# A hybrid decoder block on eight cores: softmax weights stored in three parts, an early place for the last weight load, strip transfers issued by SyncE, and a reordered norm

### Which function is being tuned?

```python
h = h + 0.5 * swiglu(rmsnorm(h, norm_ffn1), ...)       # D_FF = 2816
u = rmsnorm(h, norm_mix)
(gq, gk, gv, gr, glr, dq, dk_, dv_, iq, ik, iw, ga, gb) = split_in(u @ w_in)
y_a = gla_mixer(...)                                   # chunked gated linear attention, 4 heads
y_b = dsa_mixer(dq, dk_, dv_, iq, ik, iw, rel_bias)    # 8 heads; an indexer picks 128 keys for each query
merged = sigmoid(ga) * (y_a @ w_up_a) + sigmoid(gb) * (y_b @ w_up_b)
h = h + merged @ w_out
h = h + 0.5 * swiglu(rmsnorm(h, norm_ffn2), ...)
return rmsnorm(h, norm_final)[:, N_META:]
```

### Which lines change?

It has seven parts. (1) `pT` becomes three tensors of 4 KB in each partition, one for each round of `weighted`, each read as one run of 256 columns. (2) The first two of them, free after the second round, are a new place `parts`; `fd5` takes it, and SP issues it ahead of `f1g0`. `h2s`, `x2T` and `fs` move to other addresses. (3) The four strip transfers are issued by SP behind the stream, not by ACT. (4) POOL makes `wl` of the chunk `G_MISC + 2` only when DVE has added the last square, and copies `hown` behind it, not ahead. (5) DVE makes the last low half `xl` ahead of the addition of the last but one square, and PE multiplies the first feature tile of chunk `G_MISC + 1` ahead of `norm_sum`. (6) `few_sums` and `spread_few` come one feature tile later. (7) 36 warm-ups in place of 30; a semaphore of a memset goes.

```diff
-WARMUP = 30
+WARMUP = 36
...
 LATE = {"gla": LOAD["dv1"], "bias": LOAD["ub0"], "rows": LOAD["ub1"], "tokens": LOAD["f1g0"],
-        "values": LOAD["f0g0"]}
+        "values": LOAD["f0g0"], "parts": LOAD["fd5"]}
...
-        pT = put("pT", [P, len(CHUNKS) - 1, ROWS])
+        pT = [put(f"pT{i}", [P, len(CHUNKS) - 1, PART]) for i in range(3)]
         P1 = put.here()
...
+                     "parts": (s["zt_mm"], 2 * KT)}
...
-            for name in LOADS[EARLY:]:
+            sp.wait_ge(s["line_st"], 16)
+            sp.wait_ge(s["act_lo"], FT)
+            for t in range(TILES):
+                sp.dma_start(strip[:, t, :], bass.AP(bias_line, t * (AH // TILES) * LINE + OWN - 1,
+                                                     [[LINE, AH // TILES], [-1, OWN], [1, NT]])).then_inc(s["strip_in"], 16)
+            for name in LOADS[EARLY:-1]:
+                if LOAD[name] == LATE["tokens"]:
+                    own(LOADS[-1])
                 own(name)
...
             for g in range(SPLIT, G_END):
+                if g == G_MISC + 2:
+                    pool.wait_ge(s["ss_acc"], 2 * KT - 1)
                 lo(g)
-                if g == G_MISC + 1:
+                if g == G_MISC + 2:
                     pool.wait_ge(s["evac"], G_MISC)
                     pool.tensor_copy(hown[:, :, :], hT[:, :, OWN0:NT]).then_inc(s["hown_ok"], 1)
...
-            act.wait_ge(s["act_lo"], FT)
-            act.wait_ge(s["line_st"], 16)
-            for t in range(TILES):
-                act.dma_start(strip[:, t, :], bass.AP(bias_line, t * (AH // TILES) * LINE + OWN - 1,
-                                                      [[LINE, AH // TILES], [-1, OWN], [1, NT]])).then_inc(s["strip_in"], 16)
             act.activation(rms2[:, :], eps[:, :], ACT.Sqrt)
...
-                    chunk_mm(2, KT, xh, xl, None, range(0, 2))
+                    chunk_mm(2, KT, xh, xl, None, range(0, 3))
                     few_sums()
-                    chunk_mm(2, KT, xh, xl, None, range(2, 5))
+                    chunk_mm(2, KT, xh, xl, None, range(3, 6))
                     spread_few()
-                    chunk_mm(2, KT, xh, xl, None, range(5, KT))
+                    chunk_mm(2, KT, xh, xl, None, range(6, KT))
...
             chunk_mm(G_MISC, KT, xh, xl, (s["x_lo"], KT))
+            chunk_mm(G_MISC + 1, KT, xh, xl, None, range(0, 1))
             norm_sum()
-            chunk_mm(G_MISC + 1, KT, xh, xl)
+            chunk_mm(G_MISC + 1, KT, xh, xl, None, range(1, KT))
...
                     if last and m:
                         x_low(m - 1, V_MIX, 1)
-                        add_square(m - 1)
+                        if m < KT - 1:
+                            add_square(m - 1)
             x_low(KT - 1, V_MIX, 1)
+            add_square(KT - 2)
             add_square(KT - 1)
```

More of the change, by code:

```diff
@@ L254, in build @@
         put = region(P0, Z0)
-        pT = put("pT", [P, len(CHUNKS) - 1, ROWS])
+        pT = [put(f"pT{i}", [P, len(CHUNKS) - 1, PART]) for i in range(3)]
         P1 = put.here()
-        put = region(P0, P1)
+        P2 = P0 + 2 * (P1 - P0) // 3
+        x2T = region(R1 + 4 * FT * OWN, Z1)("x2T", [P, KT, OWN])
+        put = region(R2 + 4 * NL * GH * OWN + 4 * BANK)
         h2s = put("h2s", [P, KT, OWN])
-        x2T = put("x2T", [P, KT, OWN])
-        fs = [put(f"fs{i}", [P, BANK]) for i in range(2)]
+        fs = [put("fs0", [P, BANK]), region(R2 + 4 * BANK)("fs1", [P, BANK])]
+        put = region(P2, P1)
         fa = [put(f"fa{i}", [P, BANK]) for i in range(2)]
@@ L318, in build @@
         for n, start, end in (("bias", P1, arena_bytes), ("rows", H0, A0), ("gla", C0, P0), ("tokens", A1, R1),
-                              ("values", Z1, R2)):
+                              ("values", Z1, R2), ("parts", P0, P2)):
             late[n] = region(start, end)(f"late_{n}", [P, min(RCOLS, (end - start) // 4)])
@@ L327, in build @@
         names = """vecs_in consts2 biases w_hi w_lo w_used evac x_hi x_lo squared ss_acc ss_sum rms_ok
-            few_ok spread rstd_ok eps_ok lvl_cast ones_ok anew zh_ok wz_ok mz_ok ukeep_ok um_ok prm_ok ul_ok prm_in pl_ok gnorm_in
+            few_ok spread rstd_ok lvl_cast ones_ok anew zh_ok wz_ok mz_ok ukeep_ok um_ok prm_ok ul_ok prm_in pl_ok gnorm_in
             sig gated gated2 act_hi act_lo line_mm line_ok line_st strip_in uown_g uown_ok u_ok hown_ok iw_mm iw_ok
@@ L345, in build @@
         late_free = {"bias": (s["lm_ok"], TILES), "gla": (s["lg_first"], 1), "rows": (s["pt_mm"], TILES + 2),
-                     "tokens": (s["zt_mm"], 3 * KT), "values": (s["ring_used"], plain.index("gv1") + 1)}
+                     "tokens": (s["zt_mm"], 3 * KT), "values": (s["ring_used"], plain.index("gv1") + 1),
+                     "parts": (s["zt_mm"], 2 * KT)}
         def ring_free(name):
@@ L503, in _ @@
             hi(SPLIT)
-            act.wait_ge(s["eps_ok"], 1)
+            act.wait_ge(s["w_lo"], 1)
             act.activation(rms2[:, :], eps[:, :], ACT.Sqrt)
@@ L643, in weights_T @@
                 act.wait_ge(s["pt_mm"], i + 1)
-                act.activation(pT[:, :, tile * P:(tile + 1) * P], pb[:, bank, :].rearrange("p (c n) -> p c n", n=P),
+                part, o2 = (1 + tile % 2, tile // 2 * P) if tile < TILES else (0, (tile - TILES) * P)
+                act.activation(pT[part][:, :, o2:o2 + P], pb[:, bank, :].rearrange("p (c n) -> p c n", n=P),
                                ACT.Copy).then_inc(s["pt_ok"], 1)
@@ L1028, in _, with weighted @@
             own_part(GATE_BANKS[2], "gb1", lambda k: ukeep[:, k - KT // 2, :], BANK, 1)
-            def weighted(m, bank, rows, out):
+            def weighted(m, bank, part, rows, out):
                 pe.matmul(out(pb[:, bank, 0:PART]), utok0[0:3 * STACK, m * P:(m + 1) * P], rows(pT0[0:3 * STACK, :]),
@@ L1035, in weighted @@
                     if c:
-                        mm = pe.matmul(out(pb[:, bank, 0:PART]), utok[0:n, c - 1, m * P:(m + 1) * P], rows(pT[0:n, c - 1, :]),
+                        mm = pe.matmul(pb[:, bank, 0:PART], utok[0:n, c - 1, m * P:(m + 1) * P], pT[part][0:n, c - 1, :],
                                        start=False, stop=c == len(CHUNKS) - 1)
@@ L1045, in _ @@
                     pe.wait_ge(s["zt_ok"], m - 1)
-                weighted(m, m % 2, lambda x: x[:, AH * OWN:ROWS], lambda x: x)
+                weighted(m, m % 2, 0, lambda x: x[:, AH * OWN:ROWS], lambda x: x)
             def gla_values(j):
@@ L1099, in _ @@
                     pe.wait_ge(s["zt_ok"], (half + 1) * KT + m - 1)
-                    weighted(m, m % 2, lambda x: pair_heads(x[:, 0:AH * OWN], half),
+                    weighted(m, m % 2, 1 + half, lambda x: pair_heads(x[:, 0:AH * OWN], half),
                              lambda x: x.rearrange("p (a n) -> p a n", a=2))
@@ L1246, in normed @@
                 dve.tensor_tensor(two(dst), wide(PAIR[g]), two(rstd[:, :]), ALU.mult).then_inc(s["evac"], 1)
-            dve.memset(eps[:, :], EPS).then_inc(s["eps_ok"], 1)
+            dve.memset(eps[:, :], EPS)
             def lo(g):
```

### What does the profiler show before the change?

How to read it: one execution, slowest core, us unless ns; L and a number is a source line. 1 busy time by engine, 2 the same in 40 slices (tenths; PEclk the granted TensorE clock), 3 DMA queues, 4 the chain that set the end, 5 groups by cost and what they waited for, 6 DMA issues and landing times. The chain is left out here.

```text
span 700.1 us, 11490 instructions; the slowest of 8 cores (693.2 to 700.1 us)
## 1 busy us (share of the span) xinstructions
PE 680.3 (97%) x5079; PEld 582.3 (83%) x5079; DVE 271.7 (39%) x346; ACT 209.8 (30%) x328; POOL 190.3 (27%) x134
## 2 busy tenths in 40 slices
PE   8999999999999999999999989999999999999986
PEld 8999999999999999999999988745666777863343
DVE  3553443354245423542354876195533000020101
ACT  4632322322232223222322623217644231111110
POOL 0244523642454245424543441010090000000000
PEclk9999999999999999999999999999999999999998
DMA  8346735833742144214421422549970989999993
GB/s 238 105 126 167 215 94 162 242 92 106 200 147 61 46 135 122 62 46 133 123 61 46 125 91 71 212 164 307 342 277 23 327 271 333 326 321 323 326 341 144
DMA packets 24505, 123.44 MB, mean 176 GB/s; under 512 B 2864, under 2 KB 5680, under 8 KB 19976
## 3 DMA queue, kind: packets, MB, share of 16 engines
q1 hardware_dynamic: 23488, 121.21, 55.2%
q10 hardware_dynamic: 968, 1.51, 0.7%
HBM read 122.42 MB, written 0.28 MB: 175 GB/s over the span
## 5 line engine op out<-in xcount | busy, mean ns | idle before, releaser
L419 POOL TENSOR_TENSOR wl<-raw,wh 128x1024 fp32r<-128x1024 f32 (+2 forms) x94 | 170.3, 1815 | 264.9 <-ACT wh L472 239.4
L758 PE MATMUL pb<-xh,wh 128*128 128x264 f32 x784 | 161.4, 287 | 5.6 <-DVE xl L1226 3.9
L758 PE MATMUL pb<-xh,wl 128*128 128x264 f32 x784 | 160.2, 286 | 0.0
L758 PE MATMUL pb<-xl,wh 128*128 128x264 f32 x784 | 160.1, 285 | 0.0
L472 ACT ACTIVATE wh<-raw 128x1024 fp32r<-128x1024 f32 (+2 forms) x97 | 80.6, 831 | 260.1 <-PE pb L758 237.0
L758 PEld LDWEIGHTS pb<-xh,wh 128*128 128x128 f32 x784 | 122.5, 189 | 8.1 <-issue 3.9
L758 PEld LDWEIGHTS pb<-xl,wh 128*128 128x128 f32 x784 | 121.8, 189 | 0.0
L758 PEld LDWEIGHTS pb<-xh,wl 128*128 128x128 f32 x784 | 121.8, 189 | 0.0
L758 PE MATMUL pb<-ah,wh 128*128 128x264 f32 x352 | 71.8, 285 | 0.3 <-POOL wl L419 0.3
L758 PE MATMUL pb<-ah,wl 128*128 128x264 f32 x352 | 71.6, 285 | 0.0
L758 PE MATMUL pb<-al,wh 128*128 128x264 f32 x352 | 71.6, 285 | 0.0
(11 more groups left out here) (270 smaller groups left out, 612.2 us busy)
## 6 DMA issues: line engine op xcount, KB each, us to landing
ring<-in_w_own SPq DMA_DIRECT2D x19, 2048.0 KB, 17.0
raw<-in_w_up SPq DMA_DIRECT2D x44, 512.0 KB, 4.5
ring<-in_w_own SPq DMA_DIRECT2D x20, 512.0 KB, 5.5
raw<-in_w_down SPq DMA_DIRECT2D x32, 256.0 KB, 2.7
late_gla<-in_w_own SPq DMA_DIRECT2D x3, 2048.0 KB, 17.0
late_bias<-in_w_own SPq DMA_DIRECT2D x3, 2048.0 KB, 22.2
ring<-in_w_own SPq DMA_DIRECT2D x3, 1536.0 KB, 21.5
late_rows<-in_w_own SPq DMA_DIRECT2D x2, 2048.0 KB, 14.4
```

Source lines behind the costliest of these rows:

```text
L419: pool.tensor_tensor(wl[:, g % SPLIT, 0:cols], raw[:, g % RAW, 0:cols], f(wh[:, g % SPLIT, 0:cols]), ALU.subtract).then_inc(s["w_lo"], 1)
L758: mm = pe.matmul(pb[:, b + i, 0:HALF], w, x[:, k, i * HALF:(i + 1) * HALF], start=k == 0 and n == 0, stop=k == kts - 1 and n == 2)
```

### How fast was the old version?

| | |
|---|---|
| time, median of 3 runs | 701.01 us (700.36 to 701.23) |
| profiled execution | 701.92 us; span of its slowest core (core 1) 700.1 us |
| spans of cores 0 to 7 | 697.0, 700.1, 694.0, 697.5, 699.1, 693.2, 696.7, 695.9 us |
| busy on core 1: PE, DVE, ACT, POOL | 680.3, 271.7, 209.8, 190.3 us |
| transfers on core 1 | 123.44 MB, mean 176 GB/s |

### Did it help?

The edit saved 0.61% of the run time.

The changed kernel takes 696.28 us (median of four executions; three lie between 696.15 and 696.35, and the fourth, 714.02, is of a slower state in which the cores of one die show a lower clock, which all ratios below leave out) against 700.68 for the kernel before (a fourth execution, 700.19, has joined the three behind 701.01), a ratio of 0.9939 [0.9925, 0.9953].

The account below looks back on a forecast made before the run. TensorE, busy 97% of the span, was taken as the bound, with gains only from its roughly 20 us idle and low-clock stretches. Terms -0.5, -4.5 and +1.4 gave -3.6 us, from 701.01 to 697.4 us, range 695.2 to 699.8.

Parts of the forecast that it names:

- the three terms: Whole kernel: first norm -0.5, second norm -4.5, last load +1.4, in sum -3.6 us.
- The second norm, -4.5: Norm near 411: PE's wait for `xl`, the slow clock behind it and the later pauses all go, 4.5 us gained.
- three items in a row: Second norm: `xl` wait 2.09, slow clock 1.55 and pauses before the gate products 0.85 us, added up.
- The last load, +1.4: Down projection: `fd5` issued early delays the other loads, partly offset by a filled queue hole; 1.4 us slower.
- the count by bytes: Last loads: all bytes in 1.4 us earlier, `fd4` now last, PE starting on it 1.0 us later.
- the count by queue: Last loads: the early megabyte costs 3.3 us, the filled hole returns 1.4, so loads land 1.9 us later.
- The first rival: Last load: the hole is not filled, since the neighbour core takes what is left; 699.3 us, chance 0.19.
- the sentence on the pair's shared memory: Last load: paired cores share bandwidth, so a filled hole is taken from the neighbour and `fd5` costs nearly its whole time.
- The first norm, -0.5: First norm: moving the small sums one feature tile later covers PE's 0.74 us wait for `ssum`; 0.5 us gained.
- The start, 0: Program start: six more warm-ups, 1.1 us, hide under PE's 1.80 us idle on core 1; counted as 0.
- The strips on the load queue and the split `pT`, 0: Strips issued by SP hold no load, and split `pT` only changes addresses; 0, bounds -0.5 and +0.5 for `pT`.
- The rival of the falling clock: Down projection: the clock falls after load waits, `fd4` and `fd5` run at half clock; 702.8 us, chance 0.04.

Follow-up runs that it names:

- c3_fd5_alone: Kernel before with only the split `pT`, the early `fd5` and ScalarE's changed wait for the small constant: 699.05 us, 0.9997 of the kernel before.
- a3_strips_act: Changed kernel with only the strip transfers put back on ScalarE's queue: 700.79 us, 1.0026 of the kernel before.
- b1_order_old: Changed kernel with the old order of DVE's square additions and PE's norm sum, POOL's new wait kept: 694.38 us, 0.9932 of the kernel before.
- a2_pool_early: Changed kernel with POOL's subtraction and copy of `hown` early again, as in the kernel before: 696.75 us, 0.9965 of the kernel before.
- a1_fd5_last: Changed kernel with only the early place of `fd5` undone, so it is the last load again: 694.73 us, 0.9940 of the kernel before.
- b2_few_old: Changed kernel with the first norm's few sums and their spreading back in their old place: 694.38 us, 0.9923 of the kernel before.
- a4_warm30: Changed kernel with 30 warm-up matmuls in place of 36: 693.51 us, 0.9907 of the kernel before.

### Why was the prediction right, step by step?

The sign was right, the time came within 1.1 us, and the cause named for it is the cause. Of the three terms one held and two did not. Those two, -0.5 and +1.4, both measured about 0; that their errors have opposite signs is luck, and what is left of them, 0.9 us, is most of the distance from 697.4 to 696.28. The one term that held gives 701.0 - 4.7 = 696.3 by itself.

**The second norm, -4.5: right.** The third column gives 384.0 (mean of the kernel before and c3_fd5_alone) to 379.3 (mean of the nine profiles of kernels that have both parts), 4.7 us. Wait, fall and pauses went together as said. What the prediction did not see is how they hang together, and the kernel before already shows it. All its cores wait 2.06 to 2.09 us for `xl`. On three of them (1, 4, 5) the clock falls behind it, to 0.89 in the mean of 408 to 424, and these pause for 0.2 to 0.9 us before the gate products; the five whose clock stays at 1.00 pause for 1.6 to 2.0. Most of what the fall took, the shorter pause gave back. The prediction took the stretch as three items in a row, of which the strips held 0.85. But the strips set the reciprocal to 423, whatever happens to `xl`; PE's wait for `xl` only used up time that it would have stood for the reciprocal. Without the strips' move, the removal of the `xl` wait is a loss (a3_strips_act, 1.0026; the other parts, worth about nothing, are in that run too), the removal of the strips' delay alone is 2.4, and both are 6.0. The sum of idle times was right because the change takes both; as a price list for its parts it was wrong.

**What cures it.** The prediction gave part of the credit to putting the last low half ahead of the addition. The runs give it all to POOL's wait with the later copy: b1_order_old loses nothing, a2_pool_early loses 2.2 us.

**The last load, +1.4: wrong in size; it is 0.** Two pairs of kernels, of which the first differs in it alone and the second also in the split `pT` and in what ScalarE's root of the first norm waits for, put the kernel with the early load 0.2 us (changed against a1_fd5_last) and 0.5 us (c3_fd5_alone against the kernel before) below the other, both inside the intervals. The step that failed is the size of the hole. The prediction read 1.4 us off one stretch of core 1; in the mean of the eight cores the last byte is in 2.4 us earlier (58.7 against 61.2), 1.5 on core 0. With 2.4 in place of 1.4 the count by bytes puts `fd4` at its old start and the count by queue 0.9 us later, where it was set 1.0 and 1.9 late, and 0.3 was measured; the late `fd2` and `fd3` go into waits that PE had anyway ahead of `fd4`. The first rival, a hole that is not filled, is refuted by the two timings, and by the share of 0.96 with its neighbour at 1.03 in the same 4 us. With it falls the sentence on the pair's shared memory: the Trainium skill ("HBM Reference", Specifications (TRN2)) says that the pair shares the bandwidth, but the cost of nearly a whole megabyte that I drew from this did not come.

**The first norm, -0.5: wrong; it is 0.** Start and first norm together take 49.5 us in the mean of the kernels with 30 warm-ups and old sums, and 49.5 in those with 36 and new sums. The wait for `ssum` at 26 is gone in the changed kernel, as forecast, but with the old sums it is gone too on seven of eight cores once PE starts later (b2_few_old, 0.47 us on the eighth).

**The start, 0: wrong; it costs 0.6 us in the mean.** The prediction read the cover off core 1, which set the time in that one execution, and gave the price, up to 1.1 us, for a core whose activations come early; most cores are such cores. The six warm-ups cost 0.6 us of mean start and return 0.5 in the first norm, which is why that norm's column falls by the forecast 0.5 us for another reason than the one given.

**The strips on the load queue and the split `pT`, 0: right.** c3_fd5_alone has the split and is level with the kernel before. SP issued the strips by 419.2, and no wait of PE follows up to 436.

**The rival of the falling clock** has its mechanism right and its price wrong. On core 3 of the kernel after `fd2` took 5.36 us after a wait of 2.08. But such falls were there before the change as well, so they are no new cost: the column "second stage to end" has 71.0 before and 71.5, 69.8 and 69.8 after. Nor does the wait alone settle whether a fall follows: 2.08 us ahead of `fd2` on core 3 was followed by 5.36 us, 1.83 us in the earlier trace rows by full speed, and 1.74 us on core 0 of a1_fd5_last too.

**Open.** Whether 30 warm-ups beat 36 in the slowest core's time: a4_warm30 has the lowest ratio, but the changed kernel did not stand beside it, and its interval touches that of the changed kernel.

### What carries over to other kernels?

Two delays that end at the same point are one path and not two entries of a list: before pricing the removal of one, move the other engine's chain up and see where it stands. Test each alone and both, since here one alone made the kernel slower and both gave 6 us. A cover read on the slowest core of one execution (warm-ups under a wait) holds for that core, and so does a hole in its transfers; read them on all cores before a price is put on them. For a load that is moved forward, look at when the last of the loads with a wait behind it lands and not at the first ones, which only lengthen waits that were there.

### What did the runs show of the hardware?

**VectorE stands still while GpSimd's subtraction runs.** In a2_pool_early two additions of 0.69 us took 3.71, and their end is POOL's end plus 1.38, on all eight cores. In the earlier trace rows the last low half ended 0.58 us behind POOL's subtraction. The copy of the own columns takes 0.61 us alone and 1.08 beside DVE. The Trainium skill ("SBUF — State Buffer", "SBUF: two separate sides") has one rule for this: a VectorE operation with two inputs in SBUF and a GpSimd operation that reads SBUF exclude each other, and the one that starts second is blocked until the first is done. The rows agree: both kinds of DVE operation here read two tensors, and the delay is what was left of POOL's instruction, 2.33 of 2.33 us in a2_pool_early and 2.11 of 2.28 in the earlier trace rows.

**Issuing some transfers takes long.** The four strip transfers (1.1 MB) hold the issuing queue for 11 to 12 us, on ACT and on SP alike, and go on moving at a transfer share of 0.13 and some 50 GB/s until about 428 us; the 1 MB of `fd5` is issued in 0.33 us. The Trainium skill ("DMA: Bandwidth & Descriptors", "Why a DMA increments its semaphore by 16 and not by 1") says that the largest number up to 16 that divides the sizes of the slowest dimensions of both patterns is how many of the 16 transfer engines a transfer uses. A strip's source pattern has 2 there, which by that rule gives an estimate of 2 of 16, 0.125: the trace agrees, with 0.13 to 0.14 on core 3 from 412 to 428. That this is also why the issue takes so long was not tested.

**Constant products in the pauses keep the clock, at their own price.** Ahead of each of three loads 1.3 us of them kept the clock up on every core; they took 3.9 us, and the time did not change by more than the noise.
